# Expert weights: twenty places by a table for four rounds, a ring of twelve behind, and the context's products in rounds three to six

### What is the reference?

```python
def hierarchical_moe(h, w_rg, b_rg, w_re, b_re, w1, w3, w2):
    # 8 groups of 8 experts; a token chooses one group, and two experts in it
    ...
    def expert_block(args):
        xblk, e = args
        return (jax.nn.silu(xblk @ w1[e]) * (xblk @ w3[e])) @ w2[e]
    ...

def second_block(x, c, ctx, ...):
    ...
        kv_c = hc @ w_in[i][:, K_OFF:V_END]
        k_c, v_c = jnp.split(kv_c, 2, axis=-1)
    ...
```

### Which lines change?

Places are now pairs of 1 MB tiles with names. A table, made when the kernel is built, gives each pair of tiles of rounds 0 to 3 the place whose last use is the oldest; the pair `VL` takes down tiles only, and `CK` and `VL` drop out before the context's keys and values are written there. Rounds 4 to 6 are written out and use the ring of twelve, later rounds are the loop (`SET` goes from 5 to 7). The context's products move from rounds 1 to 4 to rounds 3 to 6. Some semaphores are merged (`lbd` with `ang`, `lb` with `sincos`), with the same waits.

```diff
-        MRING = 12
         beside = area(M0 - 2048, 6, 2048)
-        EXTRA = {(0, 12): 0, (0, 13): 1, (0, 14): 2, (0, 15): 3, (0, 16): 4, (0, 17): 5, (0, 20): 6, (0, 21): 7,
-                 (1, 6): 0, (1, 7): 1, (1, 10): 4, (1, 11): 5}
-        extra_pairs = [beside[:, 4:6, :], None, AR[:, 0:4096].rearrange("p (w n) -> p w n", w=2)]
-        extra_single = {2: VC.rearrange("p t c -> p (t c)"), 3: area(2048, 2048), 6: LATE[:, :],
-                        7: area(4096, 2048)}
-
-        def extra_at(j, r):
-
-            return EXTRA.get((r, j)) if isinstance(r, int) else None
-
-        def ring_at(j, r):
-
-            if isinstance(r, int) and r < 2:
-                turns = [(q, i) for q in range(2) for i in range(NM) if extra_at(i, q) is None]
-                n = turns.index((r, j))
-                return n % MRING, 16 * (n // MRING + 1)
-            return j % MRING, r * 32 + 16 * (j // MRING)
+
+        PLACES = {"B0": beside[:, 0:2, :], "B1": beside[:, 2:4, :], "B2": beside[:, 4:6, :],
+                  "X": AR[:, 0:4096].rearrange("p (w n) -> p w n", w=2),
+                  "CK": area(2048, 4096).rearrange("p (w n) -> p w n", w=2)}
+        for _i in range(4):
+            PLACES[f"R{_i}"] = ring[:, (C_BASE + 2 * _i) % RING:(C_BASE + 2 * _i) % RING + 2, :]
+
+        SINGLES = {("VL", 0): VC.rearrange("p t c -> p (t c)"), ("VL", 1): LATE[:, :]}
+        FIRST_PLACES = ["B2", "B1", "B0", "R0", "VL", "R1", "R2", "X", "CK", "R3"]
+        RING_PLACES = ["B0", "B1", "R0", "R1", "R2", "R3"]
+        MRING = 2 * len(RING_PLACES)
+        BIG, SET = 4, 7
+        UNITS = NM // 2
+        GONE = {"CK": 3 * UNITS + 2, "VL": 3 * UNITS + 5}
+
+        place_of, turn_of, before = {}, {}, {}
+        last_use = {}
+        for _n in range(SET * UNITS):
+            _r, _u = divmod(_n, UNITS)
+            _down = moe_order[2 * _u][0] == "down"
+            if _n < len(FIRST_PLACES):
+                _p = FIRST_PLACES[_n]
+            elif _r < BIG:
+                _p = min((n, p) for p, (n, _) in last_use.items()
+                         if (_down or p != "VL") and _n < GONE.get(p, SET * UNITS))[1]
+            else:
+                _p = RING_PLACES[_u % len(RING_PLACES)]
+            past = last_use.get(_p)
+            turn = past[1] + 1 if past else 1
+            for _h in range(2):
+                place_of[_r, 2 * _u + _h] = (_p, _h)
+                turn_of[_r, 2 * _u + _h] = turn
+                if past:
+                    _q, _v = divmod(past[0], UNITS)
+                    up = moe_order[2 * _v][0] == "up"
+                    before[_r, 2 * _u + _h] = _q * NM + 2 * _v + (2 if up else 1 + _h)
+            last_use[_p] = (_n, turn)
+
+        def place(j, r):
+            return place_of[r, j] if isinstance(r, int) else (RING_PLACES[j // 2 % len(RING_PLACES)], j % 2)
 
         def expert_pair(j, r):
-
-            x = extra_at(j, r)
-            if x is not None:
-                return extra_pairs[x // 2]
-            m = ring_at(j, r)[0]
-            if m < MRING - RING:
-                return beside[:, m:m + 2, :]
-            s = (C_BASE + m - (MRING - RING)) % RING
-            return ring[:, s:s + 2, :]
+            return PLACES[place(j, r)[0]]
 
         def expert_slot(j, r):
-            x = extra_at(j, r)
-            if x in extra_single:
-                return extra_single[x]
-            if x is not None:
-                return expert_pair(j - j % 2, r)[:, j % 2, :]
-            m = ring_at(j, r)[0]
-            return beside[:, m, :] if m < MRING - RING else ring[:, (C_BASE + m - (MRING - RING)) % RING, :]
+            p, h = place(j, r)
+            return SINGLES[p, h] if (p, h) in SINGLES else PLACES[p][:, h, :]
 
         def arrived(j, r):
 
-            x = extra_at(j, r)
-            if x is None:
-                m, n = ring_at(j, r)
-                return f"arr_m{m}", n
-            if x in (6, 7):
-
-                return "single", 48
-            if x in (2, 3):
-                return f"arr_x{x}", 16
-            return f"arr_x{x - x % 2}", 32 * (r + 1)
-
-        def used_before(j, r):
-
-            if not (isinstance(r, int) and r < 2):
-                return r * NM + (j - MRING + 1)
-            x = extra_at(j, r)
-            if x is not None:
-                past = [q * NM + i + 1 for (q, i), y in EXTRA.items() if y == x and (q, i) < (r, j)]
-                return max(past, default=None)
-            turns = [(q, i) for q in range(2) for i in range(NM) if extra_at(i, q) is None]
-            n = turns.index((r, j))
-            if n < MRING:
-                return None
-            q, i = turns[n - MRING]
-            return q * NM + i + 1
-
-
-        CTX_AT = {(1, 3): 0, (2, 1): 1, (2, 3): 2, (3, 1): 3, (3, 3): 4, (4, 3): 5}
-
-        SET = 5
+            p, h = place(j, r)
+            if isinstance(r, int):
+                return f"arr_{p}_{h}", 16 * turn_of[r, j]
+            return f"arr_{p}_{h}", r * 32 + 16 * (last_use[p][1] - 2 * SET + 1 + j // MRING)
+
+
+        CTX_AT = {(3, 3): 0, (4, 1): 1, (4, 3): 2, (5, 1): 3, (5, 3): 4, (6, 3): 5}
+
         CHUNKS = T // SLOT
 
 
-        CTX_SLOT = [extra_single[3], extra_pairs[0][:, 0, :]]
+        CTX_SLOT = [("CK", 0), ("B2", 0)]
 
         def ctx_slot(n):
-            return CTX_SLOT[n % 2].rearrange("p (k n) -> p k n", k=DK)
+            p, h = CTX_SLOT[n % 2]
+            return PLACES[p][:, h, :].rearrange("p (k n) -> p k n", k=DK)
 
         def ctx_arrived(n):
-            return ("arr_x3", "arr_x0")[n % 2], (16, 64)[n % 2] + 16 * (n // 2 + 1)
+            p, h = CTX_SLOT[n % 2]
+            return f"arr_{p}_{h}", 16 * (last_use[p][1] + n // 2 + 1)
+
+        def expert_done(p, h):
+
+            n = last_use[p][0]
+            return max(r * NM + j + (2 - h if moe_order[j][0] == "up" else 1) for (r, j), v in place_of.items()
+                       if v == (p, h) and r * UNITS + j // 2 == n)
...
+            def first(p, h):
+                return next(j for j in range(NM) if place_of[0, j] == (p, h))
+
             def early_expert(j):
 
-                if j == 14:
+                if place(j, 0) == ("VL", 0):
                     sp.wait_ge(S("mla_pv"), MH // 2)
-                elif j == 3:
+                elif place(j, 0) == ("B1", 1):
                     sp.wait_ge(S("gla_s"), len(LEVELS) + 1)
-                elif j == 12:
+                elif place(j, 0) == ("B2", 0):
                     sp.wait_ge(S("gla_o_ps"), 1)
-                elif j == 1:
+                elif place(j, 0) == ("B0", 1):
                     sp.wait_ge(S("mean_sq"), nth("o"))
                 else:
                     sp.wait_ge(S("ogT_ps"), 1)
@@ -670,10 +668,10 @@
             def stream_a():
                 for f in range(1, NA):
                     if f == results[of["gate"][5]][1] + RING:
-                        early_expert(14)
+                        early_expert(first("VL", 0))
                     if f == NA - 2:
-                        for j in (3, 12, 1):
-                            early_expert(j)
+                        for p, h in (("B1", 1), ("B2", 0), ("B0", 1)):
+                            early_expert(first(p, h))
                     if f >= RING:
                         sp.wait_ge(S("res_a"), last_result[f - RING] + 1)
                     sp.dma_start(slot_view(f), fills[f][0]).then_inc(S(f"arr_a{slot_of(f)}"), 16)
@@ -683,7 +681,7 @@
 
             def expert_dma(j, r, g):
                 kind, e, half = moe_order[j]
-                dst, there = expert_slot(j, r), S(arrived(j, r)[0])
+                dst, there = expert_slot(j, r), S("arr_%s_%d" % place(j, r))
                 if kind == "down":
                     src = a["w2"][0, bass.ds(g * EPG + e, 1), :, :].rearrange("o (p c) n -> p (o c) n", p=P)
                     sp.dma_start(dst.rearrange("p (c n) -> p c n", c=2), src).then_inc(there, 16)
@@ -693,41 +691,42 @@
                     sp.dma_start(dst.rearrange("p (k n) -> p k n", k=DK), src).then_inc(there, 16)
 
             stream_a()
-            early_expert(13)
-
-            for j in (4, 5, 0, 2, 6, 7, 8, 9, 15, 16, 17, 21, 10, 20, 11):
-                if MRING - RING <= j < MRING:
-                    f = NA - MRING + j
+            early_expert(first("B2", 1))
+
+            for p, h in (("R0", 0), ("B1", 0), ("B0", 0), ("R0", 1), ("R1", 0), ("R1", 1), ("R2", 0), ("R2", 1), ("X", 0), ("X", 1),
+                         ("CK", 0), ("CK", 1), ("R3", 0), ("VL", 1), ("R3", 1)):
+                if p[0] == "R":
+                    f = NA - RING + 2 * int(p[1]) + h
                     sp.wait_ge(S("res_a"), last_result[f] + 1)
                     if f in summed_until:
                         sp.wait_ge(S("seven_dve"), summed_until[f])
-                elif j == 20:
+                elif p == "VL":
 
                     sp.wait_ge(S("rank_ps"), 1)
-                elif j in (15, 16, 17, 21):
+                elif p in ("X", "CK"):
 
```

(38 more changed lines are left out.)

### What did one profiled run look like?

The page is one execution under the profiler, slowest core; times in us unless marked ns, Lnnn a source line. Parts: engine busy times, 40 slices in busy tenths (PEclk is TensorE's granted clock), DMA queues, the critical chain, the costliest instruction groups (busy, mean ns, idle before and its releaser), DMA issues.

```text
span 1197.5 us, 12790 instructions
## 1 busy us (share of the span) xinstructions
PE 1130.9 (94%) x4976; PEld 639.2 (53%) x4976; DVE 509.4 (43%) x862; ACT 237.8 (20%) x454; POOL 113.8 (10%) x116
## 2 busy tenths in 40 slices
PE   7999999999999999998988788899999999999995
PEld 6877888857434454442423232354448844457642
DVE  2246548474121202020202020476755666566676
ACT  2222654103010001010100000121001011058611
POOL 0015334000000000000000000000000020046300
PEclk9999999999999999998999998999999999999998
DMA  9999343667999999999999999954455454462310
GB/s 314 358 301 334 105 141 108 219 229 296 394 404 400 371 407 421 413 416 419 414 422 421 421 422 422 347 203 140 141 176 191 160 178 156 141 215 93 111 22 35
DMA packets 117621, 325.74 MB, mean 272 GB/s; under 512 B 9024, under 2 KB 62784, under 8 KB 92992
## 3 DMA queue, kind: packets, MB, share of 16 engines
q1 hardware_dynamic: 111752, 317.24, 70.2%
q0 software_dynamic: 1536, 4.20, 1.1%
q10 hardware_dynamic: 4280, 3.57, 0.9%
HBM read 322.89 MB, written 1.05 MB: 270 GB/s over the span
## 4 chain that ended last, share of the span: by engine, by line
PE 79%; DMA 13%; DVE 3%; ACT 2%; issue 1%; POOL 1%; SPq 0%; DVEq 0%; POOLq 0%; ACTq 0%
PE bank L821 23%; PE bank L800 16%; PE bank L1147 15%; DMA ring<-in_w 12%; PE bank L1188 6%; PE bank L803 5%; PE bank L1159 2%; PE bank L1310 1%; PE bank L1122 1%; PE bank L1162 1%; PE bank L1330 1%; PE bank L1298 1%; PE bank L923 1%; PE bank L1174 1%; PE bank L1226 1%
## 5 line engine op out<-in xcount | busy, mean ns | idle before, releaser
L800 PE MATMUL bank<-HT,ring 128*128 128x256 f32 x864 | 192.7, 380 | 0.0
L1147 PE MATMUL bank<-ring,AR 128*64 128x512 f32 x560 | 162.3, 619 | 25.8 <-DMA AR<-in_w 14.9
L800 PEld LDWEIGHTS bank<-HT,ring 128*128 128x128 f32 x864 | 162.6, 190 | 27.8 <-issue 6.5
L2331 DVE TENSOR_TENSOR AR<-AR,bank 128x256 f32<-128x256 f32 x32 | 13.5, 421 | 271.2 <-ACT AR L1573 270.7
L821 PE MATMUL bank<-ring,AR 128*128 128x512 f32 x280 | 122.1, 594 | 3.0 <-DVE AR L1890 1.8
L1147 PE MATMUL bank<-AR 128*64 128x512 f32 x336 | 110.1, 632 | 4.3 <-DMA AR<-in_w 4.2
L1147 PEld LDWEIGHTS bank<-ring,AR 128*64 128x64 f32 x560 | 47.6, 141 | 114.7 <-issue 112.1
L821 PE MATMUL bank<-ring,HN 128*128 128x512 f32 x224 | 97.3, 592 | 0.0
L821 PEld LDWEIGHTS bank<-ring,AR 128*128 128x128 f32 x280 | 52.5, 190 | 68.5 <-issue 66.9
L1188 PE MATMUL bank<-ring,AR 128*64 128x512 f32 x352 | 79.6, 594 | 0.0
L1756 POOL TENSOR_TENSOR SM<-SM 128x2 f32<-128x2 f32 (+3 forms) x8 | 11.6, 1449 | 681.8 <-DVE SM L1872 641.5
(11 more groups left out here) (388 smaller groups left out, 1378.7 us busy)
## 6 DMA issues: line engine op xcount, KB each, us to landing
ring<-in_w SPq DMA_DIRECT2D x120, 1024.0 KB, 16.4
AR<-in_w SPq DMA_DIRECT2D x71, 1024.0 KB, 13.4
ring<-in_w_in SPq DMA_DIRECT2D x60, 1024.0 KB, 7.0
ring<-in_w_mod SPq DMA_DIRECT2D x12, 1024.0 KB, 10.4
AR<-in_w_in SPq DMA_DIRECT2D x6, 1024.0 KB, 15.2
ring<-in_w_out SPq DMA_DIRECT2D x4, 1024.0 KB, 5.0
ring<-in_w_ple_gate SPq DMA_DIRECT2D x4, 1024.0 KB, 9.4
AR<-in_bias POOLq DMA_DIRECT2D x32, 128.0 KB, 2.5
```

Of the source, the lines that this page charges most:

```text
L800: mm = pe.matmul(bank[:, part * T:part * T + T], w[:, k, c0 + part * P:c0 + part * P + P], act[:, k, :], start=(k == 0), stop=(k == k_n - 1))
L1147: mm = pe.matmul(bank[e * SLOT:e * SLOT + SLOT, :].rearrange("p (w n) -> p w n", w=2), xg, w, start=(k == 0), stop=(k == DK - 1))
L2331: V_.tensor_tensor(SGM[:, p % 2], SGM[:, p % 2], bank[:, 0:FE], ALU.mult).then_inc(S("moe_dve"), 1)
```

### How fast was the old version?

| what | value |
|---|---|
| time, median of 3 runs | 1199.41 us (1198.46 to 1199.89) |
| the profiled execution: time | 1199.38 us |
| the profiled execution: span | 1197.5 us |
| granted TensorE clock, mean | 0.987 |
| TensorE (PE) busy | 1130.9 us, 94% |
| VectorE (DVE) busy | 509.4 us, 43% |
| ScalarE (ACT) busy | 237.8 us, 20% |
| share of the chain that ended last | PE 79%, DMA 13%, DVE 3%, ACT 2% |
| HBM read | 322.89 MB |

### Faster or slower?

The edit hardly moved the run time (-0.42%).

The kernel after takes 1194.38 us (1193.17 to 1194.7), the kernel before 1199.14 us (1198.46 to 1200.0), each the median of 6 runs. The ratio is 0.9958, with a 95% interval of 0.9945 to 0.9970. That is 4.76 us less by the medians. The forecast was 1193.2 us, 6 us less, with faster as the likely side (0.86).

What follows compares the result with a forecast made beforehand. The prediction took the DMA queue of expert weights to set the pace from 299.5 to 750 us. Gains of 0.9 + 4.3 + 0.9 = about 6 us gave 1193.2 us, range 1189.5 to 1197.5.

Steps and rivals of the forecast that it cites:

- The queue sets the end of the stage: From 299.5 to 750 us the DMA queue sets the pace (share 0.97 to 1.02); the stage ends with the last transfer.
- Twenty places fill the holes: With twenty places and no product there, 401 to 465.4 us should recover nearly whole: 4.3 of 4.6 us.
- The two context products throttled round 2: From 401 to 465.4 us, the ring of twelve and two context products of 7.10 us each throttled the queue to 390 GB/s.
- The moved products fit into the later rounds: Products taking 14.2 us in each of rounds 4 and 5 fit, since TensorE is busy 188.9 of 220.4 us.
- The feared way to 1203 us: Later rounds: moved products hold back the twelve places, the queue starves by more than it gained; slower by over 0.2%: 0.04.
- The first stretch stays as it is: From 299.5 to 343.6 us no gain, though 420 GB/s would give 1.8 us: both kernels begin with twenty places.
- The sum, about 6 us: Gains from bringing 343.6 to 529.6 us towards 420 GB/s: 0.9 + 4.3 + 0.9 = about 6 us.
- the second stretch: 343.6 to 401 us, 403 GB/s: recovers only in part, 0.9 of 2.3 us, as its share is 0.99.
- the third: 401 to 465.4 us, 390 GB/s: recovers nearly whole, 4.3 of 4.6 us.
- the fourth: 465.4 to 529.6 us: brought from 414 to 420 GB/s, gives 0.9 us.

### Why was the prediction right, and where its sum was off?

**The main cause.** The time fell by 4.76 us (1199.14 to 1194.38) because the queue that brings the expert weights no longer runs out of free places in rounds 1 and 2 (about 344 to 465 us). In the trace before, the DMA share, 1.01 with a full queue, falls to 0.85, 0.92, 0.42 and 0.96 in four windows of 5 us between 350 and 415 us, 4.45 us of idle queue (its holes) in all. After, the share is 1.01 in each. TensorE's last wait for weights ends 453.1 us after the first expert product before, and 448.3 us after. What follows the stage of the experts takes 434.4 us in both.

**"The queue sets the end of the stage": right.** 4.45 us of idle queue at 350 to 415 us came out as 4.8 us at 741 us, some 330 us later. The other way it holds too. With the table, but each of the eight extra places used only once, holes of 9.65 us opened between 305 and 355 us and of 4 us at 515 to 525 us, and the kernel took 1210.26 us, against 1195.92 with the extra places in use. The second hole comes from the order: where the table ends and the ring begins, one pair is given the place of the pair directly before it.

**"Twenty places fill the holes": right, and more than is needed.** With the table of places alone, the products in their old rounds and the loop kept, the queue has no hole between 345 and 415 us, the last wait ends 448.6 us after the first product, and the kernel takes 0.9974 of the time before (0.9962 to 0.9986). That is 3.1 us of the 4.5 that the queue gives; in its trace 1.5 us are lost again behind the stage, with a clock of 0.83 from 765 to 775 us, where the kernel before has 1.00. That table had eighteen, sixteen and fourteen places in rounds 1 to 3.

**"The two context products throttled round 2": wrong as a cause of its own.** With only the products moved (and rounds 5 and 6 written out), the kernel took 1.0003 of the time before (0.9994 to 1.0012). The hole at 405 us went, so the first of these products did hold back the places that the queue waited for. But one of like size came at 380 to 390 us: 4.65 us of idle queue against 4.45. Rounds 5 and 6 written out without the move took 1204.73 us, so the times alone would allow the move a gain of 4.5 us; the traces put none of it in the queue, whose last wait ends after 453.9 us with the move and 454.4 without. In the change, the move's use is that it leaves the places free which the products' weights and results need. But the table with fewer places, the products in their old rounds and rounds 5 and 6 written out as in the change took 1193.76 us against the change's 1194.38, so the move brings no time that these runs can show.

**"The moved products fit into the later rounds": right.** From 529.6 to 750 us TensorE is busy for 203.3 of 220.4 us instead of 188.9, and the share of the DMA stays at 1.01. The feared way to 1203 us, products that hold up the ring of twelve in the later rounds and starve the queue, did not happen.

**"The first stretch stays as it is": right.** From 299.5 to 343.6 us the queue moved 403 GB/s before and 397 after. In the profiled execution of the changed kernel the stage starts 0.8 us later, and these fixed bounds count that as a loss.

**The sum, about 6 us: the step that was mis-sized.** The sum took the lack of GB/s against 420 as time that more places could give back: 0.9 us for the second stretch (343.6 to 401 us, only in part), 4.3 for the third (401 to 465.4 us) and 0.9 for the fourth (465.4 to 529.6 us). By the idle share, 0.80 + 0.45 = 1.25 us were missing in the second, 2.95 + 0.25 = 3.2 us in the third and nothing in the fourth. A good part of the lower rate was not hunger. The transfers of the context's weights run at fewer GB/s with the queue full: with the table alone, and these transfers in their old rounds, the third stretch has no hole and moves 414 GB/s, not the 421 of the changed kernel. In the kernel before one of them shows so:

```profile
420.00:425.00 5.00, 5.00 (x24) 1.66 (x22) 0.00 (x0) 0.38 (x1) 0.00 (x0) 1.00 1.07 385
```

and in the kernel after, now in later rounds:

```profile
490.00:495.00 5.00, 5.00 (x26) 1.58 (x22) 1.15 (x3) 0.38 (x1) 0.00 (x0) 1.00 1.05 378
685.00:690.00 5.00, 5.00 (x26) 1.66 (x22) 1.15 (x3) 0.77 (x2) 0.00 (x0) 1.00 1.05 384
```

That loss is not removed, it moves with the six transfers. Between 529.6 and 745 us the rate falls from 420 to 416 GB/s, 215.4 x 4/420 = 2.1 us that the sum put at nothing. By the rates after, the second stretch gave 57.4 x 18/420 = 2.5 us and not 0.9, the third 64.4 x 31/420 = 4.8 and not 4.3, the fourth 64.2 x 4/420 = 0.6 and not 0.9. So the total of 6 us came near the measured 4.8 in part by luck: a term that was too small and a loss that was left out stand against each other. The context's transfers move pieces of 1 KB (256 columns of a row), those of the expert weights pieces of 8 KB. The Trainium skill ("DMA: Bandwidth & Descriptors", Specifications) has 512 B as the least size for full rate. These traces differ, 378 to 385 GB/s with pieces of 1 KB against 421 with 8 KB, but no run here changed the size of the pieces alone.

**A difference of the two profiles that is not the change's.** The two profiled executions differ by 5.7 us of span, more than the queue gives. After the last wait the same 16 products took 5.33 us before, with a granted clock of 0.50, the lower level (1.2 GHz), from 746 to 749 us, and 3.65 us after, at full clock. The queue's 4.8 us and these 1.7, less the 0.8 us by which the stage starts later, make the 5.7. It is not a matter of the places: the two kernels with the table and the products in their old rounds took 5.35 us there, and the kernel before with only the products moved 3.65. Which of the two the other runs had isn't shown. The timeline of PE, before:

```profile
745.58 5.33 PE L1147 MATMUL bank<-ring,AR 128*64 128x512 f32 x16 [2.12 <-DMA ring<-in_w]
```

and after:

```profile
741.54 3.65 PE L1146 MATMUL bank<-ring,AR 128*64 128x512 f32 x16 [2.24 <-DMA ring<-in_w]
```

**What stays open.** Rounds 5 and 6 written out in the kernel before made it slower, 1.0036 of its time (1.0023 to 1.0049), with a stage of the experts as long as before (470.2 against 470.6 us). Its slowest runs had a lower mean clock (0.978 to 0.979) than its quicker ones (0.985 to 0.987), and what lowers it isn't shown. The changed kernel has these rounds written out too and gains the full amount. Why one suffers and the other does not isn't shown. Nor is it shown whether the loop costs something with the table: kept as before it gave 1195.92 us, written out 1193.76, on different chips and with overlapping intervals.

### What carries over to other kernels?

Where one queue of transfers paces a stage, look at its share in short windows: here 4.45 us of holes came back as 4.8 us at the end, though they lay some 330 us before it and the compute engine was fully busy there. Size the gain of deeper prefetch from the idle share and not from the rate alone: here the transfers of small pieces lowered the rate with the queue full and took that loss along when they were moved. Moving compute away from where it holds places can merely move the hole; only more free places closed it here. When the order of places changes from one scheme to another, check that no tile gets the place of the one just before it. And compare a run that makes two edits with a run that makes the second alone: here writing out two rounds changed the time by itself.

### What did the runs show of the hardware?

- A full queue of 1 MB transfers (8 KB pieces) brought 421 GB/s into this one core from 343.6 to 465.4 us of the changed kernel. The Trainium skill ("DMA: Bandwidth & Descriptors", Specifications) has 435 GB/s as the ceiling of the fabric, and the trace stays just under it. The same table of the Trainium skill has about 358 GB/s as the HBM limit of a core, one half of what a stack gives to two. Here one core runs alone, and the measured rate is above that.
- A transfer of the same 1 MB in 1 KB pieces pulled a window of 5 us down to 378 to 385 GB/s, at a share of 1.05 to 1.07.
- Writing out two rounds of a loop, which changed no transfer and no product, made the kernel before slower by a ratio of 1.0036, and its runs fell into 1201 to 1202 and 1205 to 1207 us, with clocks of 0.985 to 0.987 and 0.978 to 0.982.
